# Modulation in strips, modulation pieces requested earlier in the merge, and first queries loaded in the last projection tile

**Trace summary.** The page is one execution under the profiler, slowest core; times in us unless marked ns, Lnnn a source line. Parts: engine busy times, 40 slices in busy tenths (PEclk is TensorE's granted clock), DMA queues, the critical chain, the costliest instruction groups (busy, mean ns, idle before and its releaser), DMA issues.

```text
span 4602.2 us, 66997 instructions
## 1 busy us (share of the span) xinstructions
PE 4258.2 (93%) x26172; PEld 3086.2 (67%) x26172; DVE 1371.3 (30%) x3314; ACT 1019.6 (22%) x2360; POOL 199.0 (4%) x228
## 2 busy tenths in 40 slices
PE   9998999999999579999998899999999975999995
PEld 7555667644445379999997555667644444999995
DVE  1334666400014621111111544666301254111113
ACT  1224555300002111111110323555300120000001
POOL 0000000000000000000110000000000000000001
PEclk9999999999999789999999999999999987999998
DMA  5111001222234758887887221001112334999994
GB/s 182 58 46 48 15 15 42 83 64 64 64 118 162 248 162 264 262 253 242 255 259 222 84 75 51 15 15 42 41 38 78 121 121 140 315 312 317 310 315 162
DMA packets 577538, 653.26 MB, mean 142 GB/s; under 512 B 36260, under 2 KB 510980, under 8 KB 577368
## 3 DMA queue, kind: packets, MB, share of 16 engines
q1 hardware_dynamic: 563064, 605.77, 41.2%
q0 software_dynamic: 14304, 45.10, 3.9%
HBM read 579.95 MB, written 70.86 MB: 141 GB/s over the span
## 4 chain that ended last, share of the span: by engine, by line
PE 73%; issue 11%; DVE 4%; DMA 1%; ACT 1%; DVEq 0%; SPq 0%; POOL 0%; POOLq 0%; ACTq 0%
PE PS L621 47%; PE PS L625 6%; PE PS L773 6%; PE PS L907 6%; PE PS L831 3%; PE PS L824 2%; PE PS L751 1%; PE PS L1040 1%; DVE arena L1632 1%; DVE arena L1634 1%; DVE arena L1638 1%; DMA arena<-in_b_ada 1%; DVE arena L1315 1%; PE PS L636 1%; PE PS L837 1%
## 5 line engine op out<-in xcount | busy, mean ns | idle before, releaser
L621 PE MATMUL PS<-arena 128*128 128x128 f32 (+7 forms) x14016 | 2829.2, 363 | 21.4 <-ACT arena L1222 5.0
L621 PEld LDWEIGHTS PS<-arena 128*128 128x128 f32 x14016 | 2108.9, 194 | 722.3 <-issue 613.1
L1315 DVE TENSOR_TENSOR arena<-arena,PS 128x160 f32<-128x160 f32 (+3 forms) x336 | 125.2, 382 | 1665.2 <-ACT arena L1295 882.3
L625 PEld LDWEIGHTS PS<-arena 128*128 128x128 f32 (+1 forms) x3078 | 369.7, 141 | 317.1 <-issue 220.3
L625 PE MATMUL PS<-arena 128*128 128x128 f32 (+1 forms) x3078 | 468.3, 279 | 68.4 <-DVE arena L1315 37.9
L773 PE MATMUL PS<-arena 96*128 96x512 f32 (+1 forms) x800 | 364.0, 537 | 32.1 <-DMA arena<-q_window 17.7
L1295 ACT ACTIVATE arena<-PS 128x160 f32<-128x160 f32 (+1 forms) x256 | 74.5, 291 | 1371.6 <-PE PS L621 1371.6
L907 PE MATMUL PS<-arena 128*128 128x512 f32 x576 | 260.7, 607 | 11.5 <-DVE arena L1315 7.2
L1468 DVE TENSOR_REDUCE arena<-PS 128x1 f32<-128x512 f32 (+1 forms) x384 | 231.0, 603 | 86.5 <-PE PS L773 69.3
L1149 ACT ACTIVATE arena<-PS 128x256 f32<-128x256 f32 (+1 forms) x408 | 199.2, 489 | 255.3 <-PE PS L625 244.0
L1315 DVE TENSOR_TENSOR arena<-PS,arena 128x64 f32<-128x64 f32 (+5 forms) x332 | 113.8, 383 | 355.3 <-PE PS L907 147.3
(11 more groups left out here) (161 smaller groups left out, 1855.4 us busy)
## 6 DMA issues: line engine op xcount, KB each, us to landing
arena<-in_w_exp_gate SPq DMA_DIRECT2D x128, 1024.0 KB, 6.2
arena<-in_w_exp_up SPq DMA_DIRECT2D x128, 1024.0 KB, 8.6
arena<-in_w_exp_down SPq DMA_DIRECT2D x128, 1024.0 KB, 9.7
arena<-in_w_ada SPq DMA_DIRECT2D x24, 2048.0 KB, 15.9
arena<-in_w_in SPq DMA_DIRECT2D x32, 512.0 KB, 5.3
h_transposed<-arena SPq DMA_DIRECT2D x20, 512.0 KB, 4.2
x_mid<-arena SPq DMA_DIRECT2D x18, 512.0 KB, 2.7
moe_sum<-arena SPq DMA_DIRECT2D x18, 512.0 KB, 3.0
```

Source lines behind the costliest of these rows:

```text
L621: m = pe.matmul(o, lt, rh, start=start and i == 0, stop=stop and i == n - 1)
L625: return pe.transpose(o, i, ident)
L1315: return dve.tensor_tensor(o, x, y, op)
```

**Starting point.**

- measured: 4607.45 us, median of 3 (4604.62 to 4610.23)
- profiled execution: 4603.86 us, span 4602.2 us
- mean granted TensorE clock: 0.962
- TensorE (PE) busy: 4258.2 us, 93%
- VectorE, ScalarE busy: 1371.3 us (30%), 1019.6 us (22%)
- DMA: 653.26 MB, mean 142 GB/s
- DMA between 10 and 30 us: 388 to 390 GB/s
- chain that ended last: PE 73%, issue 11%, DVE 4%

**Task.**

```python
for l in range(DEPTH):                       # 2 layers, 256 context + 1024 latent tokens, D = 1024
    m_l = adaln(c, w_ada[l], b_ada[l])       # silu(cond) @ w + b, split in 6 parts of 1024
    m_c = adaln(c_ctx[None], w_ada[l], b_ada[l])
    h_l = modulate(x_l, m_l[0], m_l[1])      # x * (1 + scale) + shift
    h_c = modulate(x_c, m_c[0], m_c[1])
    y_c, y_l = token_mixer(h_c, h_l, ...)    # projections, windowed and latent attention, gated merge
    x_l = layer_norm(ALPHA * x_l + m_l[2] * y_l, ...)
    h_l = modulate(x_l, m_l[3], m_l[4])
    x_l = layer_norm(ALPHA * x_l + m_l[5] * ec_moe(h_l, ...), ...)
    # the same for the context in layer 0
# token_mixer's merge:
(sigmoid(g_a) * (o_a @ w_oa) + sigmoid(g_b) * (o_b @ w_ob)) @ w_out
```

**Patch.** The first four modulation pieces are computed as strips too, without the bias matmul, each in a bank of its own; ScalarE copies each to SBUF, TensorE transposes it into 128 columns of bank 7, and VectorE takes its two useful columns of every 32 and adds the bias. In the merge of layer 0, SyncE requests a block's weights and then at once the modulation piece that belongs to it, instead of both blocks' weights and then both pieces. The masks move from one end of the arena to a place that projection leaves free and that the merge weights overwrite later; so the first two query tiles and the masks can be loaded within the last projection tile, and the first merge weights wait until the last masked maximum is taken. The waits on the last stores from the buffers that attention overwrites go to ScalarE and VectorE.

```diff
-        mask = at(R + 22016, 2, 768)
+        mask = at(O + 21632, 2, 768)          # mwt, the merge weights, begins at O + 21968
+        adt = at(O + 17100, 4, P)
...
 # SyncE, projection
                 def step(t, n, last):
+                    if last:
+                        if l:
+                            sp.wait_ge(*L[0]("g2", TT))
+                        sp.wait_ge(*s("qM_st", 16 * (TT - 1)))
+                        sp.wait_ge(*s("qW_st", 16 * (TT - 1)))
+                        for u in range(2):
+                            q_tile(TL[l][0], u)
+                        for u in range(2):
+                            ld(mask[:, u, P:], a["wmask"], s["m_in"])
+                            ld(mask[:, u, 0:P], a["wmask"][:, 512:640], s["m_in"])
...
                 sp.wait_ge(*s("qM_st", 16 * TT))
                 sp.wait_ge(*s("qW_st", 16 * TT))
-                for u in range(2):
-                    q_tile(TL[l][0], u)
-                for u in range(2):
-                    ld(mask[:, u, P:], a["wmask"], s["m_in"])
-                    ld(mask[:, u, 0:P], a["wmask"][:, 512:640], s["m_in"])
                 sp.wait_ge(*s("m_in", 64))
...
 # SyncE, merge: weights(i, then) now calls then(i, u) after the loads of block u
+                sp.wait_ge(*s("mxW", 16 * NPAIR[l]))
                 weights(0)
...
+                def next_mod(i, u):
+                    sp.wait_ge(G["ada"], i * 2 + u - 1)
+                    sp.nop(nofuse=True)
+                    ada_load(0, i * 2 + u + 4, adB, u)
+                    ada_store(0, i * 2 + u + 2, u)
                 with sp.Fori(1, 4) as i:
-                    weights(i)
-                    if l == 0:
-                        for u in range(2):
-                            sp.wait_ge(G["ada"], i * 2 + u - 1)
-                            sp.nop(nofuse=True)
-                            ada_load(0, i * 2 + u + 4, adB, u)
-                            ada_store(0, i * 2 + u + 2, u)
+                    weights(i, next_mod if l == 0 else None)
...
 # TensorE: ada_strips(o, w, b=None) leaves out the bias matmul and counts adS where b is None
+                    def columns(c):
+                        pe.wait_ge(G["adR"], c + 1)
+                        return tr(PS[:, 7, c * P:(c + 1) * P], adt[:, c, :])
                     for c in range(4):
                         pe.wait_ge(G[f"ad{c}"], 16)
-                        for b in range(4):
-                            j = c * 4 + b
-                            m = mms(PS[:, 6, 2 * j:2 * j + 2], [(adA[:, c, k, b * P:(b + 1) * P], silp[:, k, 0:2]) for k in range(KD)])
-                    m.then_inc(G["adA"], 1)
+                        ada_strips(PS[:, (0, 1, 2, 6)[c], 0:P], adA[:, c])
+                        if c:
+                            columns(c - 1)
+                    columns(3).then_inc(G["adA"], 1)
...
 # ScalarE
+            for c in range(4):
+                act.wait_ge(G["adS"], c + 1)
+                A(adt[:, c, :], PS[:, (0, 1, 2, 6)[c], 0:P], ACT.Copy).then_inc(G["adR"], 1)
...
 # ScalarE and VectorE, before attention
+                act.wait_ge(*s("h_st", 16 * TT))
+                if l:
+                    act.wait_ge(*L[0]("out_st", 16 * TT))
...
 # VectorE
-                m = TTR(modT[:, 0, v, 0:2, :]..., PS[:, 6, 0:32].rearrange("p (j v) -> p j v", v=2)[:, :, v], bcol, ALU.add)
+                m = TTR(modT[:, 0, v, 0:2, :]..., PS[:, 7, :].rearrange("p (j r) -> p j r", r=32)[:, :, v], bcol, ALU.add)
```

More of the change, by code:

```diff
@@ L238, in sems @@
             return {n: ctx.enter_context(nc.semaphore(n)) for n in names}
-        G = Sems(sems("id_in const_in cond_in cT bT silc ad0 ad1 ad2 ad3 adA ada_in0 ada_in1 ada rowc mod_st0 mod_st1 modr_in modT modT_cp mod1 bars zf0 zf1 zf2 zf3 zf4 zf5 zf6 zf7".split()))
+        G = Sems(sems("id_in const_in cond_in cT bT silc ad0 ad1 ad2 ad3 adS adR adA ada_in0 ada_in1 ada rowc mod_st0 mod_st1 modr_in modT modT_cp mod1 bars zf0 zf1 zf2 zf3 zf4 zf5 zf6 zf7".split()))
         counts = layer_counts(TT, NCH[0], 1)
@@ L423, in _, with q_tile @@
                     keep_x(0)
+                def q_tile(t0, u):
+                    ld(qMt[0:MQ, u].rearrange("p a b -> p (a b)"), qM_d[ds(t0 + u, 1)].rearrange("o p n -> (o p) n"), s[f"q_in{u}"])
+                    ld(qWt[:, u].rearrange("p a b -> p (a b)"), qW_d[ds(t0 + u, 1)].rearrange("o p n -> (o p) n"), s[f"q_in{u}"])
                 def step(t, n, last):
+                    if last:
[8 more added lines that the diff above has]
+                            ld(mask[:, u, 0:P], a["wmask"][:, 512:640], s["m_in"])
                     sp.wait_ge(*s("h_a", t + 1))
@@ L438, in _ @@
                 tiles(sp, step)
-                def q_tile(t0, u):
-                    ld(qMt[0:MQ, u].rearrange("p a b -> p (a b)"), qM_d[ds(t0 + u, 1)].rearrange("o p n -> (o p) n"), s[f"q_in{u}"])
-                    ld(qWt[:, u].rearrange("p a b -> p (a b)"), qW_d[ds(t0 + u, 1)].rearrange("o p n -> (o p) n"), s[f"q_in{u}"])
                 sp.wait_ge(*s("h_st", 16 * TT))
@@ L478, in _, with weights @@
                         edges(lp, u)
-                def weights(i):
+                def weights(i, then=None):
                     for u in range(2):
@@ L492, in weights @@
                         ld(mwt[:, u, 20:24, :], a["w_ob"][l].rearrange("(k p) n -> p k n", p=P)[:, :, ds(f * P, P)], s[f"mw_in{u}"])
+                        if then:
+                            then(i, u)
+                sp.wait_ge(*s("mxW", 16 * NPAIR[l]))
                 weights(0)
@@ L630, in _, with ada_strips @@
             pe.matmul(PS[:, 3, 0:16], brow[0:16, :], ident[0:16, 0:16], start=True, stop=True).then_inc(G["bT"], 1)
-            def ada_strips(o, w, b):
+            def ada_strips(o, w, b=None):
                 for k in range(KD):
                     for j in range(4):
-                        pe.matmul(o[j * 32:(j + 1) * 32, :], silp[:, k, :], w[:, k, j * P:(j + 1) * P], start=k == 0, stop=False)
+                        m = pe.matmul(o[j * 32:(j + 1) * 32, :], silp[:, k, :], w[:, k, j * P:(j + 1) * P], start=k == 0, stop=b is None and k == KD - 1)
+                if b is None:
+                    m.then_inc(G["adS"], 1)
+                    return
                 for j in range(4):
@@ L1326, in _ @@
             for v in range(2):
-                m = TTR(modT[:, 0, v, 0:2, :].rearrange("p a b -> p (a b)"), PS[:, 6, 0:32].rearrange("p (j v) -> p j v", v=2)[:, :, v], bcol, ALU.add)
+                m = TTR(modT[:, 0, v, 0:2, :].rearrange("p a b -> p (a b)"), PS[:, 7, :].rearrange("p (j r) -> p j r", r=32)[:, :, v], bcol, ALU.add)
             m.then_inc(G["mod1"], 1)
@@ L1539, in pair @@
                             maxima(p, *nx, "B", lambda: copy_chunk(p, *nx, "A"))
+                dve.wait_ge(*s("h_st", 16 * TT))
+                if l:
+                    dve.wait_ge(*L[0]("out_st", 16 * TT))
                 led_pairs(l, dve, lead, pair)
```

**After the run.** The kernel now needs 1.6% less time.

The kernel takes 4534.19 us after the change (median of 4, 4532.47 to 4535.0), against 4608.84 us before (median of 4, 4604.62 to 4610.39): 74.65 us less, a ratio of 0.9841 with a 95% interval of 0.9827 to 0.9854. The profiled execution after took 4533.75 us, of which the span is 4532.1 us; its mean granted clock is 0.963, against 0.962 before. TensorE is busy 4215.3 us, still 93% of the span.

What follows compares the result with a forecast made beforehand. The prediction took TensorE, busy 93% of the span, to bound the kernel. Gains of 23 (start), 33 (merge) and 12 us (entries), less a 3 us cost, made 65 us: 4542 us, range 4528 to 4560.

Steps and rivals of the forecast that it cites:

- The three gains: Start, merge of layer 0 and entries to attention: about 23, 33 and about 12 us to be gained.
- a charge for the later merge weights: Layer 0: 3 MB of merge weights start only after the last masked maximum; 3 us charged, none in layer 1.
- the reason given for the start: Projection weights land behind the modulation and norms wait for constants; transposes begin near 65 us, about 23 us gained.
- late pieces in the merge: Merge of layer 0: three even blocks lose a 9.13 us wait and slow strips, 3 x about 11 = 33 us gained.
- The entries to attention: Wait for first queries: layer 0 gets nearly all back, layer 1 a third because of GpSimd's key copies; about 12 us.
- The strongest way to a slower kernel: Mean granted clock falling from 0.962 to 0.948 would cost about 66 us, leaving 4608 us; chance of slower 0.02.

**Why the prediction was right, and where its terms were off.**

The forecast was 4542 us, 65 us of gain, within 4528 to 4560 us; measured were 4534.19 us, 74.65 us of gain. The direction, the three places and their order held. One term failed: a charge for the later merge weights, which cost nothing. The three gains were each put a little low, and the reason given for the start covers only part of what happened there.

**The main cause: late pieces in the merge.** About half of the gain comes from three modulation pieces of 2 MB in the merge of layer 0 that were asked for only when TensorE had come to need them: one at 993.51 us, with TensorE idle from 992.96 us. With that order of requests changed alone, the kernel took 4572.69 us against 4608.37 us, 35.7 us less; the trace shows the merge at 436.2 us instead of 471.67 us. Each late piece cost twice: TensorE stood 10.1 to 10.4 us for it, and the 64 strip matmuls behind the stall took 3.3 to 3.6 us, the first of them at a granted clock of 0.50, against 1.96 us where matmuls had run up to them. That is some 35 us for three. The prediction had reckoned 33 us, three times 9.13 us of DMA on the chain and the slow strips: the mechanism held, and the size was 2.5 us low, mainly because the chain put down to the DMA only the time from its last request on, while TensorE's own idle time was 10.2 us. The Trainium skill, page "TensorE: Matmul & The Clock Gate", section "Loop structure matters more than you think", warns of a loop with a DMA wait between its matmuls, where the engine goes cold; the trace agrees, with 0.50 granted to the strips after 10.2 us without work.

**The start: what waits behind a removed cost.** The first two modulation parts took TensorE 54.75 us as 256 matmuls of two columns, 214 ns each. As strips the same work, four pieces of 512 columns, takes 12.7 us of matmuls between the arrivals of its weights and ends at 33.3 us instead of 66.4 us. The prediction said that not these 33 us but about 23 would be gained, because the projection weights land later and the first tile's norms wait for constants that SyncE asks for behind them, and it put the transposes behind the norms near 65 us. Against 89.55 us in the kernel before that makes 24.5 us, so its 23 does not follow from its own times. The transposes came at 62.86 us, 0.05 us behind the norms, which had begun at 58.61 us with the constants' arrival; the time for the constants and norms was 2 us too long.

That less than 33 us would be gained held; the constants are the smaller part of the reason. In the trace of the whole change 3.2 us of the 33.1 us were lost at the projection weights, for which TensorE stood 5.53 us until 38.79 us, 3.2 us up to the transposes, 2.68 us of them the wait for the norms, and 1.6 us behind that wait at a granted clock of 0.51; 25.1 us are left at the second tile. With the constants in time the transposes could have begun at some 60.2 us, where the 48 matmuls ahead of them ended. With the strips alone the kernel took 4580.45 us, 27.9 us less; there the projection weights took 4.6 us back and the wait for the norms was 1.11 us. These shares are read from the traces; no run moved the weights or the constants.

The page "TensorE: Matmul & The Clock Gate" of the Trainium skill, section "LDWEIGHTS (loading the stationary operand)", puts a weight load's time by its columns. The trace before agrees in direction only: loads of 32 columns in the strips take 131 ns on average, and loads of 128 columns 194 ns in the projections, but 143 ns in the transposes.

**The entries to attention.** Both projections ended in a wait of 8.57 us and 9.15 us for the first queries. The prediction gave layer 0 nearly all of it, and layer 1 a third, because GpSimd's key copies start no sooner: 12 us together. Measured were 10.4 us and 2.3 us, 12.7 us, so both steps held. In layer 0 more was gained than the wait, since a shorter stop also left less work at the lower clock: 0.91 was granted on average over the first 20 us of attention, against 0.73 before. In layer 1 most of the wait only changed its owner: TensorE's window scores stood 7.17 us on GpSimd, whose key copies began 3.7 us behind the last projection transposes before and after alike, and which stood 6.37 us between two copies. With one more drain of GpSimd, put at the head of its part of layer 1 some 80 us earlier, that gap went, and the entry of layer 1 became 7.7 us shorter still; so this part of the gain had been held by the first drain that GpSimd meets in layer 1.

**The cost that did not come.** The masks were moved to where the first merge weights go, so these 3 MB are asked for only at the end of attention, and the prediction charged 3 us for the transfers they push back, up to the modulation piece for which, as it read the trace, the first strips of the merge wait until 891.77 us. That reading failed: the trace shows no wait there, the strips follow right behind 10.56 us of matmuls that begin at 881.28 us. After the change the merge weights were asked for from 831.40 us, 14.7 us ahead of the merge, where it had been 117.5 us; the piece was asked for 0.1 us ahead of the merge, as before, and still landed while those 10.56 us of matmuls ran. The first strips begin 10.49 us behind the first matmuls before and after alike, so the charge measured nothing. How much later the weights could come, no run shows.

**The risk that did not come.** The strongest way to a slower kernel was a lower mean clock once TensorE waits less. The mean did not fall: 0.962 before, 0.963 after.

The parts add up: alone the merge's requests gained 35.7 us, the strips 27.9 us and the earlier queries and masks 14.2 us, 77.8 us together, against 74.65 us for the whole. The difference is of the size by which executions differ.

**What to carry to other kernels.**

A load that shares a double buffer should be asked for as soon as its buffer comes free, not behind the requests of the next block: read at which time the issuing queue asked, beside the time at which the engine first stood. Count for each stall the work behind it at the lower clock too. When a long stretch of work is taken away, look up in the old trace when every other input of the next steps arrives, and follow the new path from step to step, for there can be more than one limit: here the projection weights, and then the constants.

**What was not expected of the hardware.**

GpSimd's first drain in layer 1, the first after its own indirect and direct DMAs, stands where the trace has a gap of 6.37 us, in the kernel before and in the one after; at the same line in layer 0, ahead of any such DMA, the gap is 0.13 us. With one more drain in the idle time ahead of it, the gap in layer 1 is 0.13 us too. That the DMAs make the difference fits this and is not shown apart from it.

Attention with the same instructions did not run at the same clock in every kernel's trace. From the first scores of layer 0 on, the windows of 160 to 180 us show 1.00 before, 0.91 after, 0.83 with the merge order alone and 1.00 with the earlier drain. The window of the kernel after:

```profile
512.70:532.70 20.00, 17.42 (x127) 12.04 (x128) 10.06 (x25) 9.71 (x19) 0.00 (x0) 0.91 0.02 4
```

The same window, counted from the first scores, of the kernel with the earlier drain:

```profile
510.80:530.80 20.00, 17.42 (x137) 12.04 (x138) 11.16 (x27) 10.70 (x21) 0.00 (x0) 1.00 0.01 4
```

In each of the four, TensorE pauses once in this window for nothing that the profile names. Behind a pause of 2.68 us (after) and of 3.02 us (merge order alone) matmuls ran at 0.50; behind 3.09 us (before) and 2.63 us (earlier drain) the clock stayed at 1.00. So the length of the pause alone does not decide it, and the cause stays open.

Layer 0's attention, from its first scores to the merge, took 496.1 us before and 499.6 us with the merge order alone, which leaves its instructions as they were. Effects below some 5 us are therefore read here from their own stretch of the trace, not from the difference of two times.
